# Three head groups of a chunk recorded as streams and issued interleaved, with buffers of their own

**Profile.** How to read it: one execution, slowest core, us unless ns; L and a number is a source line. 1 busy time by engine, 2 the same in 40 slices (tenths; PEclk the granted TensorE clock), 3 DMA queues, 4 the chain that set the end, 5 groups by cost and what they waited for, 6 DMA issues and landing times.

```text
span 12684.0 us, 127874 instructions; the slowest of 8 cores (12602.4 to 12684.0 us)
## 1 busy us (share of the span) xinstructions
PE 7072.8 (56%) x40860; PEld 3663.8 (29%) x40860; DVE 3423.4 (27%) x7958; ACT 4313.4 (34%) x8453; POOL 156.5 (1%) x265
## 2 busy tenths in 40 slices
PE   2445455454646454787824453554646464648778
PEld 1222222222222221555512222222222222214555
DVE  3332422323131321222224324222231312212222
ACT  2223234252626254211122232443525253541121
POOL 0000000000000000000000000000000000000000
PEclk7666676776767677888766666766767676777887
DMA  2000000000000003000020000000000000030000
GB/s 64 4 20 17 4 19 2 20 1 20 1 20 1 20 1 123 27 27 27 26 69 4 20 17 4 19 2 20 1 20 1 20 1 20 1 123 27 27 27 24
DMA packets 73073, 283.49 MB, mean 22 GB/s; under 512 B 7872, under 2 KB 7872, under 8 KB 68320
## 3 DMA queue, kind: packets, MB, share of 16 engines
q1 hardware_dynamic: 72416, 275.30, 6.5%
HBM read 206.59 MB, written 68.68 MB: 22 GB/s over the span
## 4 chain that ended last, share of the span: by engine, by line
PE 46%; ACT 20%; DVE 17%; issue 9%; DMA 7%; POOL 1%; DVEq 1%; ACTq 1%; SPq 0%; POOLq 0%
PE bank L285 32%; ACT arena_k L239 18%; PE bank L282 11%; DVE arena_k L253 10%; DMA arena_k<-hbuf 3%; PE bank L296 3%; DVE arena_k L245 2%; DMA hbuf<-arena_k 1%; DVE arena_k L257 1%; DVE arena_k L277 1%; DVE arena_k L786 1%; DMA arena_k<-x 1%; DMA arena_k<-w_in 1%; ACT arena_k L263 1%; DVE arena_k L265 1%
## 5 line engine op out<-in xcount | busy, mean ns | idle before, releaser
L239 ACT ACTIVATE arena_k<-arena_k 128x512 bf16<-128x512 f32 (+11 forms) x3411 | 1933.5, 570 | 3422.3 <-DMA arena_k<-hbuf 1528.0
L239 ACT ACTIVATE arena_k<-bank 128x512 f32<-128x512 f32 (+8 forms) x4164 | 2020.9, 499 | 2086.5 <-PE bank L285 1499.6
L285 PE MATMUL bank<-arena_w,arena_k 128*128 128x512 bf16 (+4 forms) x10232 | 2396.3, 395 | 292.2 <-DVE arena_k L253 109.4
L296 PE MATMUL bank<-arena_k 128*128 128x128 bf16 (+2 forms) x2368 | 321.9, 305 | 3585.6 <-DVE arena_k L253 2389.9
L253 DVE TENSOR_TENSOR arena_k<-arena_k 128x256 bf16<-128x256 f32 (+8 forms) x3368 | 1611.5, 485 | 2102.4 <-ACT arena_k L239 1667.7
L285 PE MATMUL bank<-arena_k,arena_w 128*128 128x256 bf16 (+3 forms) x18120 | 1932.5, 279 | 212.3 <-DVE arena_k L253 174.8
L285 PEld LDWEIGHTS bank<-arena_k,arena_w 128*128 128x128 bf16 (+2 forms) x18120 | 1541.5, 112 | 615.1 <-issue 445.1
L285 PEld LDWEIGHTS bank<-arena_w,arena_k 128*128 128x128 bf16 (+1 forms) x10232 | 994.4, 111 | 1519.2 <-issue 1144.2
L296 PEld LDWEIGHTS bank<-arena_k 128*128 128x128 bf16 (+2 forms) x2368 | 234.4, 139 | 3713.5 <-issue 3710.8
L282 PE MATMUL bank<-arena_k,arena_w 64*128 64x512 bf16 (+4 forms) x3600 | 1207.3, 420 | 166.9 <-ACT arena_k L239 121.0
L285 PE MATMUL bank<-arena_k 128*128 128x64 bf16 (+5 forms) x4164 | 755.9, 293 | 914.0 <-DVE arena_k L245 406.4
(11 more groups left out here) (29 smaller groups left out, 1017.2 us busy)
## 6 DMA issues: line engine op xcount, KB each, us to landing
arena_k<-hbuf SPq DMA_DIRECT2D x131, 512.0 KB, 3.3
hbuf<-arena_k SPq DMA_DIRECT2D x99, 512.0 KB, 2.6
arena_k<-x SPq DMA_DIRECT2D x64, 512.0 KB, 3.5
arena_k<-w_up SPq DMA_DIRECT2D x32, 1024.0 KB, 5.5
arena_k<-w_down SPq DMA_DIRECT2D x32, 1024.0 KB, 6.0
arena_k<-w_in SPq DMA_DIRECT2D x64, 417.0 KB, 3.5
out<-arena_k SPq DMA_DIRECT2D x32, 512.0 KB, 2.9
arena_k<-w_out SPq DMA_DIRECT2D x12, 512.0 KB, 4.3
```

The source lines that it names most:

```text
L239: self.S.op("act", lambda e: e.activation(out=o, in_=i, func=func, scale=s, **kw), reads=_res(in_, bias, scale), writes=_res(out, accum))
L285: self.S.op("pe", lambda e: e.matmul(o, lhsT=l, rhs=r, start=start, stop=stop), reads=_res(lhsT, rhs), writes=_res(out))
L296: self.S.op("pe", lambda e: e.transpose(out=o, in_=i, identity=d), reads=_res(in_, ident), writes=_res(out))
```

**Starting point.**

| what | value |
|---|---|
| time, median of 2 runs | 12557.28 us (12534.04 to 12580.52) |
| the profiled execution: time, span | 12685.6 us, 12684.0 us |
| busy share of the span: PE, PEld | 56%, 29% |
| busy share: DVE, ACT, POOL | 27%, 34%, 1% |
| mean granted TensorE clock of that core | 0.720 of full speed |
| chain of waits, by engine | PE 46%, ACT 20%, DVE 17%, issue 9%, DMA 7% |

**Reference program.**

```python
for l in range(DEPTH):                       # 2
    hn = rmsnorm(h, norm_mix_w[l])           # h: 4224 x 1024 per core
    proj = hn @ w_in[l]                      # 1024 x 3336
    (q_sb, k_sb, v_sb, z_ssd, x_ssd, b_ssd, c_ssd, dt_ssd,
     q_hg, f_hg, i_hg, g_hg) = jnp.split(proj, split_at, axis=-1)
    o_sb = stick_breaking_group(...)         # 4 heads of 64, all earlier keys
    o_ssd = ssd_group(...)                   # conv + silu, 8 heads, state passed from chunk to chunk
    o_hg = hgrn2_group(...)                  # 4 heads, gated, state passed from chunk to chunk
    h = h + jnp.concatenate([o_sb, o_ssd, o_hg], axis=-1) @ w_out[l]
    hn = rmsnorm(h, norm_mlp_w[l])
    h = h + jnp.square(jax.nn.relu(hn @ w_up[l])) @ w_down[l]
return h[:, CHUNK:]
```

**Modification.**

`Sched.op` can record operations instead of placing them. `chunk` records three lists (attention's q, k, v; SSD; HGRN2) and `flush_interleaved` then places them in one order, each list advancing in proportion to its length. PSUM banks are dealt out by list: attention 0, SSD 1 to 5, HGRN2 6 and 7. Aliases between the lists become buffers of their own. HGRN2's projection of 512 columns for i and g becomes two of 256. The tests of `self.stop` that are taken out did nothing at its default value.

```diff
+        self.capture = None
+
+    def flush_interleaved(self, lists):
+        self.capture = None
+        n = max(len(l) for l in lists) if lists else 0
+        idx = [0] * len(lists)
+        for step in range(1, n + 1):
+            for li, l in enumerate(lists):
+                tgt = (len(l) * step + n - 1) // n
+                while idx[li] < tgt:
+                    self.op(*l[idx[li]])
+                    idx[li] += 1
     def op(self, eng, fn, reads=(), writes=(), dma_key=None):
+        if self.capture is not None:
+            self.capture.append((eng, fn, tuple(reads), tuple(writes), dma_key))
+            return None
...
-        W["qk2"] = self.alias(W["ez"], "qk2", [128, 512], F32)
+        W["qk2"] = ak("qk2", [128, 512], F32)
-        W["MT"] = self.alias(W["qk"], "MT", [128, 8, 128], BF16)
+        W["MT"] = aw("MT", [128, 8, 128], BF16)
-        W["fm"] = [self.alias(W["acc"], "fm0", [64, 4, 128], F32, parts=64),
...
-                   W["t3"]]
+        W["fm"] = [aw(f"fm{i}", [64, 4, 128], F32, parts=64) for i in range(6)] + [W["t3"]]
-                    self.alias(W["xdt"], "fmb2", [64, 4, 128], BF16, parts=64),
-                    self.alias(W["xw"], "fmb3", [64, 4, 128], BF16, parts=64)]
+                    aw("fmb2", [64, 4, 128], BF16, parts=64),
+                    aw("fmb3", [64, 4, 128], BF16, parts=64)]
-        W["o"] = self.alias(W["y"], "o", [128, 256], F32)
-        W["eg"] = self.alias(W["y"], "eg", [128, 256], F32, woff=256)
-        W["o2"] = self.alias(W["ez"], "o2", [128, 256], F32)
+        W["o"] = ak("o", [128, 256], F32)
+        W["eg"] = ak("eg", [128, 256], F32)
+        W["o2"] = self.alias(W["o"], "o2s", [128, 256], F32) if False else aw("o2", [128, 256], F32)
...
+        streams = [[], [], []]
+        self.S.capture = streams[0]
         pqk = proj_tm(0, 0, 512)
...
-        ptq = self.bank(6, [128, 4, 128], BF16)
+        ptq = self.bank(0, [128, 4, 128], BF16)
...
-        pv = proj_tm(1, 512, 256)
+        pv = proj_tm(0, 512, 256)
         self.cp("act", X["vv"][:, c, :], pv)
+        self.S.capture = streams[1]
         U = X["U"]
...
-        pyo = self.bank(0, [128, 512])
+        pyo = self.bank(2, [128, 512])
...
+        self.S.capture = streams[2]
         for hh in range(4):
-            proj_fm(2, 2312 + hh * 64, 64, hh)
+            proj_fm(6, 2312 + hh * 64, 64, hh)
         for hh in range(4):
-            proj_fm(3, 2568 + hh * 64, 64, hh)
+            proj_fm(7, 2568 + hh * 64, 64, hh)
...
-        pke = self.bank(5, [128, 4, 64], BF16)
+        pke = self.bank(6, [128, 4, 64], BF16)
-        pfi = proj_tm(0, 2824, 512)
-        self.cp("dve", W["vtm"], pfi[:, 0:256])
+        pfi_i = proj_tm(7, 2824, 256)
+        self.cp("dve", W["vtm"], pfi_i)
-        psc = self.bank(2, [128, 4, 128])
+        psc = self.bank(6, [128, 4, 128])
-        po_ = self.bank(3, [128, 256])
+        po_ = self.bank(7, [128, 256])
-        pS = self.bank(1, [128, 256])
+        pS = self.bank(6, [128, 256])
...
-        self.sigmoid(eg, pfi[:, 256:512])
-        self.tt("dve", eg, eg, pfi[:, 256:512], ALU.mult)
+        pfi_g = proj_tm(6, 3080, 256)
+        self.sigmoid(eg, pfi_g)
+        self.tt("dve", eg, eg, pfi_g, ALU.mult)
         self.tt("dve", W["cc"][:, 512:768], o, eg, ALU.mult)
+        self.S.flush_interleaved(streams)
         pct = self.bank(7, [128, 6, 128], BF16)
```

**Forecast.** It took a chunk's chain of waits, no engine, as the bound: at best 40 us less some 5 and 7 leaves 28 a chunk, 1850 us off 12557; predicted 10700 us, 8 in 10 between 10200 and 11300.

**Outcome.** New time over old: 1.018, so slower.

| | before | after |
|---|---|---|
| time, median | 12668.54 us (10 runs) | 12869.07 us (11 runs) |
| ratio, 95% interval | | 1.018 [1.0138, 1.0222] |
| span of the profiled execution | 12684.0 us | 12882.0 us |
| PE, DVE, ACT busy | 7072.8, 3423.4, 4313.4 us | 8495.5, 3301.2, 4280.9 us |
| mean granted TensorE clock of that core | 0.720 | 0.675 |

The kernel became 1.8% slower. VectorE and ScalarE are busy for no longer than before; TensorE is busy for 1423 us more, at a lower clock, with the same work but for HGRN2's split projection.

The account below looks back on a forecast made before the run.

Parts of the forecast that it names:

- The chunk stage as one chain that no engine limits: Chunk stage, 66 chunks of about 91.6 us: one chain of waits between TensorE, ScalarE and VectorE, 6046 us in all.
- Overlap of HGRN2 and of attention's norm with SSD: In each chunk, HGRN2's 33.5 us alone and attention's some 9 us move beside SSD: at best 40 us of 92 go.
- HGRN2's 64 projection matmuls ahead of the convolution: In each chunk's front, these matmuls now go before the convolution and take some 5 us off the gain.
- Waits in program order: In each chunk, a step of one stream waits behind a late step of another on the same engine: 7 us lost.
- the 9 for attention: In the chunk's front, attention's projection and norm, between hnT and the 72 matmuls, hold it for some 9 us.
- 28 us forecast: Gain left per chunk after the losses: chunks of about 64 us, 66 x 28 = 1850 us off the kernel.
- The way named for a slower end: Every hand-over in a chunk waits for the other stream, giving back all 40 us: about 12820 us; slower had chance 0.02.
- the 4 us that it put on the split projection: In the slower case, HGRN2's split projection costs some 4 us more per chunk, 66 x 4 = 264 us.
- buffers of their own alone would do little: The copies of buffers are needed for the overlap in the chunk stage; alone they would do little.

**Why the prediction was wrong.**

The main cause of the measured 1.8% is that the merge alternates matmuls on 64 columns of TensorE's array with matmuls on 128, one by one. With only HGRN2's projections widened from 64 to 128 columns, in the same merged order, the kernel took 11510 us in place of 12869, 10% under the kernel before. With nothing merged but the projections of SSD and HGRN2, one by one, it took 14317 us at 64 columns and 12727 at 128 (one execution each).

- The chunk stage as one chain that no engine limits: right as a reading of the kernel before, and it was the assumption that failed. After the change a chunk starts with 38 us in which TensorE hardly pauses, at half clock.
- Overlap of HGRN2 and of attention's norm with SSD, at best 40 us of 92: right in kind. The stretch of HGRN2 alone went, and with one shape of matmul the merged chunk repeats every 72 us in place of 91.6, 19.6 us of gain. In the kernel with wide projections this is from one copy of the transposed outputs to the next (HGRN2's first scans, at 1525.96, 1598.08 and 1669.92, give the same):

```profile
1574.33 0.56 DVE L280 COPY arena_k<-bank 128x768 bf16<-128x768 bf16 x1 [1.16 <-PE bank L311]
...
1646.33 0.56 DVE L280 COPY arena_k<-bank 128x768 bf16<-128x768 bf16 x1 [1.31 <-PE bank L311]
```

- That HGRN2's 64 projection matmuls ahead of the convolution add "some 5 us": this is the step that failed. It priced them at what they cost in a row, in the trace before:

```profile
1525.61 1.97 PE L285 MATMUL bank<-arena_k,arena_w 128*64 128x128 bf16 x32
...
1531.58 3.52 PE L285 MATMUL bank<-arena_k,arena_w 128*64 128x128 bf16 x32 [3.99 <-DVE arena_k L253]
```

  Merged one by one with wide ones, the matmuls from the first projection to the end of the convolution took 38 us; with one shape the same matmuls took 14. Of these 24 us, 22 reach the chunk, which takes 93.9 us in the changed kernel and 72 with wide projections. The missed term of 22 us takes away more than the 19.6 us that the overlap gave.

- Waits in program order, put at 7 us a chunk: the gain fell short here too. The chunk without the changing shapes is 72 us, not 64. Its start is as forecast: from the first projection to the end of the convolution took 18.2 us before (1745.15 to 1763.40), less the 9 for attention and plus the 5 for HGRN2 is 14.2, and 14.2 was measured, though at other clocks. So the missing 8 us lie behind the convolution, and if all of them are waits, these are about 15. The sum then closes: 28 us forecast, less 22, less 8, is a loss of 2 us a chunk; 93.9 less 91.6 is 2.3, 152 us in 66 chunks, against 201 us between the medians. One such wait can be read in the kernel with wide projections: the matmuls of SSD's dt are done at 1602.06, and VectorE adds the bias at 1608.03, behind five HGRN2 operations of which several wait for ScalarE; in the kernel before that step came 0.2 us after its matmuls (1508.24 to 1508.43). No run isolated this term, and a part of it may be changes of shape that stay behind the convolution, where HGRN2's matmuls of 64 rows stand among SSD's of 128.

VectorE's lines in that wait, from the kernel with wide projections:

```profile
1603.47 0.68 DVE L268 TENSOR_TENSOR arena_k<-arena_w 64x512 bf16<-64x512 f32 x1 [0.83 <-ACT arena_w L254]
...
1606.82 1.28 DVE L268 TENSOR_TENSOR arena_w<-arena_w 64x512 bf16<-64x512 f32 x2 [0.83 <-ACT arena_w L254]
1608.03 0.15 DVE L268 TENSOR_TENSOR arena_k<-bank,arena_k 128x8 f32<-128x8 f32 x1
```

- The way named for a slower end, that every hand-over waits for the other stream, gave 12820 us, close to what was measured, by a mechanism that did not cause it: with the same order and the same waits the kernel is 10% faster than before once the shapes agree. The nearness is luck. Nor did the 4 us that it put on the split projection show: the kernel of the next line keeps the split.
- That buffers of their own alone would do little: right. With them and the three lists placed one after the other, not merged, the kernel took 12728 us, ratio 0.9965 [0.9873, 1.0058].

The low clock was part of the price. In the 38 us of mixed shapes TensorE was granted 0.50 throughout, although its rows show it busy for 37 of 38.6 us; with one shape it had 0.50 for 3.4 us of dense matmuls and then 0.96 and 1.00. With one shape at the low clock they would take 21.4 us (8 matmuls of 512 at 0.43 us and 168 of 128 at 107 ns), so some 17 of the 24 us are the changing itself and some 7 the clock that does not rise; this is an estimate from rows.

The Trainium skill, "TensorEngine Tiling (Array Packing)", Tiling Modes, Key Properties, says that changing the tiling mode drains TensorE. The traces agree as far as they reach: 233 ns for a matmul when the mode changes at every one, 107 when it never does, at the same clock. The rows show one thing more: when the shape changes, the load of a matmul's weights starts only with that matmul; with one shape it starts with the matmul before, one matmul ahead. First two lines of the changed kernel, then three of the kernel with wide projections:

```profile
1561.94 0.13 PEld L300 LDWEIGHTS bank<-arena_k,arena_w 128*64 128x64 bf16 x1
1561.94 0.32 PE L300 MATMUL bank<-arena_k,arena_w 128*64 128x128 bf16 x1
```

```profile
1588.52 0.22 PE L300 MATMUL bank<-arena_k,arena_w 128*128 128x128 bf16 x1
1588.52 0.10 PEld L300 LDWEIGHTS bank<-arena_w,arena_k 128*128 128x128 bf16 x1
1588.58 0.22 PE L300 MATMUL bank<-arena_w,arena_k 128*128 128x128 bf16 x1
```

Whether a drain is what holds the load back, no run here shows.

**What to carry to other kernels.**

When streams are merged on one engine, look at the instructions that become neighbours, not only at the waits that go: here matmuls on 64 and on 128 columns of TensorE's array cost about twice as much when they alternated one by one as with one shape at the same clock (233 ns against 107). Merge in units of whole accumulation groups, or pad the narrow matmul to the shape of its neighbours: either made this change a gain of some 9 to 10% (11532 and 11510 us). An engine busy for 44% of a stretch can become the limit when the cost of its instructions depends on their order, so a sum of durations read in one order is not safe in another.

**What the runs showed of the hardware.**

- Loading 128 weight columns instead of 64, with half the output unused, cost nothing that shows: 128 projections took 8.45 us when all were wide, 66 ns each at a clock of 0.86, where narrow ones in a row had taken 62 ns at 1.00 and 110 at 0.52. With every second one narrow the same 128 took 29.8 us.
- In the kernel that only alternates the projections, the granted clock did not rise during 26.5 us in which TensorE's rows leave no gap, and was still 0.50 in the convolution behind them, where four matmuls took 0.59 us; with one shape it was 0.86 over the same matmuls and 1.00 behind. A busy TensorE in the rows is thus no sign of a rising clock.
- Eight narrow matmuls in a row between wide ones took 0.57 us from start to the next start at full clock, about 70 ns each. Wide ones in a row at full clock start some 60 ns apart (1588.52 to 1588.58), so a group of eight pays little for its two changes of shape.
